# A two-layer streaming encoder on 8 cores: state stores, key staging, weight loads and output chunks moved in the even mixer

### What does this kernel compute?

```python
def even_mixer(h, w_in, b_f, conv_w, w_out, sconv_ctx, past):
    z = h @ w_in
    xa, gb, gc, q, k, v, fl = jnp.split(z, E_SPLITS, axis=-1)
    ca, new_sconv = causal_dwconv(gc * xa, sconv_ctx, conv_w)   # width 3
    ya = gb * ca
    logf = jax.nn.log_sigmoid(fl.astype(jnp.float32) + b_f.astype(jnp.float32))
    ...  # c = running sum of logf; 8 heads of 64, scores + c_q - c_k, causal softmax
    yb = yb.reshape(bsz, t, D_B)
    y = jnp.concatenate([ya, yb], axis=-1) @ w_out
    return y, k, v, logf, new_sconv
```

### What was edited?

- The short-conv states are written by one transfer from `sst`, 128 rows of 16 values, behind the transfers of head 0's maxima; before, each of the four channel groups had two stores of 128 rows of 2 values.
- `kst` has three tiles where it had two, and the waits of the copy into it reach back by three.
- The two weight groups `ewa` 8 and 9 are asked for after the cached values of the first pair of heads, and `ewo` 4 and 5 after those of the second pair; before, all four came ahead of the cached keys.
- Twelve output chunks, 0 to 5 of tile 0 and of tile 1, stand among the last head's steps, where it was 0 to 3 of tile 0.

```diff
@@ -94,7 +94,7 @@
 AHEAD = 3
 W_BANKS = (3, 6, 7)
 NQ = 6
-EARLY_OUT = 4
+EARLY_OUT = [(c, 0) for c in range(6)] + [(c, 1) for c in range(6)]
 
 
 def ends_block(s):
@@ -159,7 +159,8 @@
     at += [(s, 1, u) for s, u in paced(proj_units(2), 24, 98)]
     at += [(s, 1, u) for s, u in paced(value_units(1), 100, 148)]
     at += [(s, 1, u) for s, u in paced(proj_units(3), 130, 190)]
-    at += [(s, 1, u) for s, u in paced([("out", c, 0, 0) for c in range(EARLY_OUT)], 7 * NSTEP + 9, 8 * NSTEP - 2)]
+    at += [(s, 1, u) for s, u in paced([("out", c, t, 0) for c, t in EARLY_OUT[:6]], 7 * NSTEP + 6, 7 * NSTEP + 16)]
+    at += [(s, 1, u) for s, u in paced([("out", c, t, 0) for c, t in EARLY_OUT[6:]], 7 * NSTEP + 17, 8 * NSTEP)]
     at.sort(key=lambda x: x[:2])
     steps = [(h, s) for h in range(8) for s in range(NSTEP)]
     order = first_units() + [("qk", 0, s, 0) for s in range(AHEAD)]
@@ -309,8 +310,7 @@
     kT_o = dout("kT", [512, NT])
     v_o = dout("vv", [NT, 512])
     lf_o = dout("lf", [128, 136])
-    scp_o = dout("scp", [512, 2])
-    scs_o = dout("scs", [512, 2])
+    sst_o = dout("sst", [128, 16])
     cst_o = dout("cst", [128, 320])
     gv_o = dout("gv", [NS, 512])
     cpc = nc.dram_tensor("cpc", [2, 3, 128, 128], BF16, kind="Internal").ap()
@@ -415,7 +415,7 @@
         Qa = [qk_home[:, NT * 2 * (c - HELD):NT * (2 * (c - HELD) + 1)] for c in HOME]
         Ka = [qk_home[:, NT * (2 * (c - HELD) + 1):NT * (2 * (c - HELD) + 2)] for c in HOME]
         pT = [cv.bf16(512) for _ in range(4)]
-        kst = [cv.f32(416) for _ in range(2)]
+        kst = [cv.f32(416) for _ in range(3)]
         vst = [cv.f32(256) for _ in range(2)]
         mp = cv.f32(64).rearrange("p (t c) -> p t c", c=4)
         mps = cv.f32(8)
@@ -693,9 +693,10 @@
 
                 def tile_fn(t):
                     pe.wait_ge(*of("yb", 7, t))
-                    for c in range(EARLY_OUT if t == 0 else 0, DC):
-                        out_chunk(c, t, banks[count["y"] % 7])
-                        count["y"] += 1
+                    for c in range(DC):
+                        if (c, t) not in EARLY_OUT:
+                            out_chunk(c, t, banks[count["y"] % 7])
+                            count["y"] += 1
 
                 tail(2, tile_fn, lambda: ffn_first(1))
 
@@ -858,8 +859,10 @@
                                      kt == 0, ends_block(s) and kt == tiles[-1][0])
                         ins.then_inc(*sig(f"ps{wb}", *pv_key(h, s)))
                     elif kind == "out":
-                        if i == 0:
+                        if (i, j) == (0, 0):
                             out_begins()
+                        if (i, j) == (0, 1):
+                            pe.wait_ge(*of("yb", 7, 1))
                         out_chunk(i, j, wb)
                 even_out()
 
@@ -1179,7 +1182,7 @@
                             dst, name, src = Qa, "q", PS[wb]
                         else:
                             act.wait_ge(*of("kst", i, j))
-                            dst, name, src = Ka, "k", kst[(5 * i + j) % 2]
+                            dst, name, src = Ka, "k", kst[(5 * i + j) % 3]
                         for hh in range(2):
                             h = 2 * i + hh
                             if h >= NQ:
@@ -1460,7 +1463,7 @@
 
             def even_out():
                 def one(c, t):
-                    if t > 0 or c >= EARLY_OUT:
+                    if (c, t) not in EARLY_OUT:
                         out_sum(c, t)
 
                 tail(2, one, False, lambda: ffn_first(1))
@@ -1601,10 +1604,10 @@
                     if kind == "pk":
                         t0, n = TT[j]
                         dve.wait_ge(*of("pk", i, j))
-                        if nk >= 2:
-                            dve.wait_ge(*of("k out", nk - 2))
-                            dve.wait_ge(*of("k1", *divmod(nk - 2, 5)))
-                        dve.tensor_copy(out=kst[nk % 2][:, :n], in_=PS[wb][:, :n]).then_inc(*sig("kst", "kst", i, j))
+                        if nk >= 3:
+                            dve.wait_ge(*of("k out", nk - 3))
+                            dve.wait_ge(*of("k1", *divmod(nk - 3, 5)))
+                        dve.tensor_copy(out=kst[nk % 3][:, :n], in_=PS[wb][:, :n]).then_inc(*sig("kst", "kst", i, j))
                         nk += 1
                     elif kind == "v":
                         dve.wait_ge(*of("pval", i, j))
@@ -2051,7 +2054,6 @@
             clear_rows(4)
             clear_rows(5)
             pool.wait_ge(*of("aug1", 5, 1))
-            load(n_aug + 2, n_even)
 
             for f in range(15, 19):
                 pool.wait_ge(*of(*used_last(("wd", 0, f))))
@@ -2080,6 +2082,10 @@
                     pool.dma_start(out=cVb[:, :, 128 * hh:128 * hh + 64],
                                    in_=cv_in[pr].rearrange("p (j n) -> p j n", j=16)[:, :, 64 * hh:64 * hh + 64]).then_inc(
                         *dsig(f"pmv{2 + hh}", "load cv", pr, hh))
+                if pr == 0:
+                    load(n_aug + 2, n_aug + 4)
+                if pr == 1:
+                    load(n_aug + 4, n_even)
                 if pr == 2:
                     load(n_even, n_even + 4)
             n_ffn3 = items.index(("A", ("wgu", 3, 0)))
@@ -2144,13 +2150,6 @@
                 sp.dma_start(out=ub[:, 2 + SEQ:4 + SEQ], in_=ssc_in[cc * 128:(cc + 1) * 128, :]).then_inc(
                     *dsig(f"load_ssc{cc % 2}", "load ssc", cc))
 
-            def state_out(cc):
-                rs = slice(cc * 128, (cc + 1) * 128)
-                sp.wait_ge(*of("sst", cc, 1))
-                sp.dma_start(out=scp_o[rs, :], in_=sst[:, 4 * cc:4 * cc + 2]).then_inc(*dsig(f"scp_out{cc % 2}", "scp out", cc))
-                sp.dma_start(out=scs_o[rs, :], in_=sst[:, 4 * cc + 2:4 * cc + 4]).then_inc(
-                    *dsig(f"scs_out{cc % 2}", "scs out", cc))
-
             for t, (t0, n) in enumerate(TT):
                 sp.wait_ge(*of("res", 0, LG, DC - 1, t))
                 sp.dma_start(out=xe_d[:, 2:6, t0:t0 + n], in_=xT[:, 4:DC, t0:t0 + n]).then_inc(*dsig("mv2_5", "x put", t, 0))
@@ -2158,14 +2157,11 @@
             state_in(1)
             sp.dma_start(out=xe_d[:, 0:2, :], in_=xT[:, HELD:4, :]).then_inc(*dsig("mv1_2", "x put", 4, 1))
             sp.dma_start(out=flog[:, 128:256], in_=clf_in).then_inc(*dsig("mv4_6", "load plf"))
-            state_out(0)
             state_in(2)
             sp.wait_ge(*of("lf", 1))
             sp.dma_start(out=lf_o[:, 0:128], in_=flog[:, 0:128]).then_inc(*dsig("lf_out", "lf out", 0))
             sp.dma_start(out=lf_o[0:16, 128:136], in_=flog[0:16, 256:264]).then_inc(*dsig("lf_out", "lf out", 1))
-            state_out(1)
             state_in(3)
-            state_out(2)
             for w in range(2):
                 sp.wait_ge(*of("stage", w))
                 sp.dma_start(out=cpc[w].rearrange("k p t -> p k t"), in_=fstage[w].rearrange("p (k t) -> p k t", k=3)).then_inc(
@@ -2186,7 +2182,6 @@
                 sp.wait_ge(*of("cp out", k))
             forget_in(0)
             forget_in(1)
-            state_out(3)
             nk = 0
             for kind, i, j, k, _ in order:
                 if kind == "pq" and j == 0 and i > 0:
@@ -2201,8 +2196,8 @@
                 elif kind == "pk":
                     t0, n = TT[j]
                     sp.wait_ge(*of("kst", i, j))
-                    sp.dma_start(out=kT_o[i * 128:(i + 1) * 128, t0:t0 + n], in_=kst[nk % 2][:, :n]).then_inc(
-                        *dsig(f"k_out{nk % 2}", "k out", nk))
+                    sp.dma_start(out=kT_o[i * 128:(i + 1) * 128, t0:t0 + n], in_=kst[nk % 3][:, :n]).then_inc(
+                        *dsig(f"k_out{nk % 3}", "k out", nk))
                     nk += 1
                 elif kind == "v":
                     t0, n = TK[i]
@@ -2217,6 +2212,9 @@
                     sp.dma_start(out=Qa[i % NQ][96:97, 0:SEQ].rearrange("p (t q) -> p t q", t=16), in_=mT[0:16, :]).then_inc(
                         *dsig(f"m_in{i % 2}", "m in", i))
                     sp.dma_start(out=Qa[i % NQ][96:97, SEQ:NT], in_=mT[32:33, 0:NS]).then_inc(*dsig(f"ms_in{i % 2}", "ms in", i))
+                    if i == 0:
+                        sp.wait_ge(*of("sst", 3, 1))
+                        sp.dma_start(out=sst_o, in_=sst).then_inc(*dsig("sst_out", "sst out"))
                 elif kind == "qk" and i >= 2 and j == NSTEP - 1:
                     c = HOME[i % NQ]
                     sp.wait_ge(*of("s", i, NSTEP - 1))
...
```

More of the change, by code:

```diff
@@ L2406, in _post @@
     slf = st_("lf", lambda a: a[0:NS, 128:136])[None]
-    psc = st_("scp", lambda a: a.T)[None]
-    ssc_o = st_("scs", lambda a: a.T)[None]
+    psc = st_("sst", lambda a: a.reshape(128, 4, 4)[:, :, 0:2].transpose(2, 1, 0).reshape(2, 512))[None]
+    ssc_o = st_("sst", lambda a: a.reshape(128, 4, 4)[:, :, 2:4].transpose(2, 1, 0).reshape(2, 512))[None]
     tail_of = lambda a: a[:, 0:128].reshape(128, 4, 32)[:, :, 2:32]
```

### What does the profiler show before the change?

How to read it: one execution, slowest core, us unless ns; L and a number is a source line. 1 busy time by engine, 2 the same in 40 slices (tenths; PEclk the granted TensorE clock), 3 DMA queues, 4 the chain that set the end, 5 groups by cost and what they waited for, 6 DMA issues and landing times.

```text
span 2650.8 us, 46614 instructions; the slowest of 8 cores (2643.5 to 2650.8 us)
## 1 busy us (share of the span) xinstructions
PE 2573.4 (97%) x15779; PEld 1441.5 (54%) x15779; DVE 1232.3 (46%) x2266; ACT 765.3 (29%) x1457; POOL 273.5 (10%) x408
## 2 busy tenths in 40 slices
PE   6999999998999899999999999999999999999998
PEld 3555555555455455555555555555555555555554
DVE  4333242766777744424244442424376762423426
ACT  5111102324777843010113301010253451011013
POOL 2321201023000000000000000000001410000000
PEclk9999999999999999999999999999999999999998
DMA  6522314345034403130321213032272633132113
GB/s 161 93 50 53 65 22 71 104 45 99 22 60 85 79 17 60 25 56 17 60 41 25 45 25 56 17 52 46 62 201 64 180 76 53 20 61 36 25 33 129
DMA packets 113661, 165.07 MB, mean 62 GB/s; under 512 B 45504, under 2 KB 82912, under 8 KB 112544
## 3 DMA queue, kind: packets, MB, share of 16 engines
q0 software_dynamic: 51568, 95.19, 22.7%
q1 hardware_dynamic: 60720, 65.20, 7.9%
q10 hardware_dynamic: 1152, 1.70, 0.2%
HBM read 208.78 MB, written 39.15 MB: 94 GB/s over the span
## 4 chain that ended last, share of the span: by engine, by line
PE 91%; ACT 2%; DVE 2%; issue 2%; DMA 2%; POOL 1%; SPq 0%; ACTq 0%; DVEq 0%; POOLq 0%
PE ps L597 91%; DVE arena L1384 1%; ACT arena L1207 1%; DMA xT<-xT_in 0%; DMA vv<-arena 0%; POOL arena L1930 0%; ACT xT L1187 0%; DMA kT<-arena 0%; DVE arena L1622 0%; DMA yT<-arena 0%; ACT arena L1220 0%; DVE arena L1607 0%; DVE arena L1615 0%; ACT arena L1196 0%; ACT L1096 0%
## 5 line engine op out<-in xcount | busy, mean ns | idle before, releaser
L597 PE MATMUL ps<-arena,poolA 128*128 128x416 bf16 (+1 forms) x8480 | 1511.2, 339 | 10.4 <-DVE arena L1384 4.2
L597 PEld LDWEIGHTS ps<-arena,poolA 128*128 128x128 bf16 x8480 | 828.2, 98 | 667.3 <-issue 26.5
L597 PE MATMUL ps<-arena,poolB 128*128 128x416 bf16 (+2 forms) x4128 | 723.1, 333 | 0.8 <-ACT arena L1207 0.4
L1415 DVE TENSOR_TENSOR arena<-ps,arena 128x416 bf16<-128x416 f32 (+1 forms) x440 | 258.2, 588 | 931.4 <-PE ps L597 929.5
L1121 ACT ACTIVATE arena<-ps 128x416 bf16<-128x416 f32 (+1 forms) x440 | 226.2, 515 | 1400.7 <-PE ps L597 1392.1
L597 PEld LDWEIGHTS ps<-arena,poolB 128*128 128x128 bf16 x4128 | 394.6, 98 | 315.1 <-issue 10.5
L1432 DVE SCALAR_TENSOR_TENSOR xT<-ps,xT 128x416 f32<-128x416 f32 (+1 forms) x640 | 376.3, 588 | 206.4 <-PE ps L597 206.0
L597 PE MATMUL ps<-xT 128*128 128x128 bf16 (+3 forms) x848 | 192.3, 302 | 18.8 <-ACT arena L1207 6.8
L1979 POOL DMA_DIRECT2D poolA<-wgu x88 | 48.1, 548 | 1536.0 <-PE ps L597 1535.2
L1622 DVE TENSOR_REDUCE arena<-ps 128x1 f32<-128x512 f32 (+2 forms) x320 | 181.2, 606 | 30.8 <-PE ps L597 27.1
L1384 DVE SCALAR_TENSOR_TENSOR arena<-xT,pv_sb,arena 128x416 bf16<-128x416 f32 (+3 forms) x280 | 173.4, 651 | 45.0 <-ACT arena L1098 43.3
(11 more groups left out here) (157 smaller groups left out, 861.8 us busy)
## 6 DMA issues: line engine op xcount, KB each, us to landing
poolA<-wgu POOLq DMA_DIRECT2D x88, 512.0 KB, 6.2
poolB<-wd POOLq DMA_DIRECT2D x88, 256.0 KB, 10.3
xT<-xT_in SPq DMA_DIRECT2D x32, 208.0 KB, 12.6
yT<-arena SPq DMA_DIRECT2D x32, 208.0 KB, 2.1
xT<-x_even SPq DMA_DIRECT2D x6, 1032.0 KB, 7.2
toeplitz<-arena SPq DMA_DIRECT2D x32, 160.0 KB, 6.2
poolA<-ewa POOLq DMA_DIRECT2D x10, 512.0 KB, 7.1
xT<-toeplitz SPq DMA_DIRECT2D x4, 1280.0 KB, 20.1
```

What stands on the lines that cost most here:

```text
L597: return pe.matmul(out, lhsT=lhsT, rhs=rhs, start=start, stop=stop, skip_group_check=True)
L1415: dve.tensor_tensor(out=hT[gi % 2][:, fl, t0:t0 + m], in0=PS[2 + b][:, :m], in1=sg[b][:, :m], op=ALU.mult).then_inc(*sig("h", "h", i, f, t))
```

### What were the times without the change?

| | |
|---|---|
| median of 3 runs | 2657.69 us |
| profiled execution, its own time | 2652.31 us |
| span of its slowest core | 2650.8 us |
| TensorE matmul busy | 2573.4 us, 97% of the span |
| VectorE busy | 1232.3 us, 46% |
| ScalarE busy | 765.3 us, 29% |
| GpSimd busy | 273.5 us, 10% |
| chain that ended last, TensorE's share | 91% |
| TensorE busy from 600 to 700 us | 88.21 us |
| TensorE busy from 900 to 1000 us | 92.38 us |
| TensorE busy from 1200 to 1300 us | 100.00 us |

### What did the forecast say?

TensorE, busy 97% of the span, was taken to bound the kernel, so only its gaps and low-clock stretches could be won back. Start of attention 5.5 us plus last head 3.5 us gave 9 us: 2657.7 to about 2649 us, range 2641 to 2657.

### Did it help?

The edit hardly moved the run time (-0.22%).

The kernel after the change took 2650.57 us (median of 11 runs), the kernel before 2656.43 us on the same chip (11 runs): 5.9 us less, and a ratio of 0.9978 with a 95% interval of 0.9970 to 0.9987. The change is a small gain that stands clear of noise; 2649 us was forecast. Some runs of both kernels had one die at a lower clock and are left out of all ratios.

A forecast was written before the change was run, and what follows sets the result against it.

The forecast's parts named there:

- the 6 us: Start of attention: total gain counted from the moved state stores, the third key buffer and the weights put off.
- The key store behind tiny state stores: Start of attention: tiny state stores delay the key store; moving them and a third buffer return 3.46 us plus most clock loss.
- The third key tile: Start of attention: a third buffer, counted together with the moved state stores, to return TensorE's 3.46 us behind the third key copy.
- The later weights: Start of attention: putting off weight groups relieves full transfer engines (share 1.02), where TensorE idles 1.0 us in ten.
- less 0.5 us should the one larger state transfer delay a store of values: Start of attention: 0.5 us taken off the 6 us gain, in case the single state transfer holds up a value store.
- The last head: Last head: eight more chunks fill TensorE's gaps, 4.5 us back less about 1 us of new wait, net 3.5 us.
- gaps between the steps: Last head: 2.5 us of the 4.5 us back; TensorE idles 3.3 us in one window there.
- the gap at the end: Last head: 1.0 us of the 4.5 us back; TensorE idles 2.0 us in the second window.
- 1.0 us of clock: Last head: 1.0 us of the 4.5 us back, from the second window's clock of 0.86, which costs 1.4 us.
- new wait for the fetch of x: Last head: the first norm comes sooner than the last chunk of x, whose fetch takes 7.2 us; about 1 us lost.

### Why the forecast of 2649 us came out at 2650.6 us

The forecast was a gain of 9 us; 5.9 us were measured. The way and the range were right and so was the main mechanism, but every part of the sum came out smaller than counted, and one loss larger: at the start of attention 4.3 us of the 6 us, behind it a loss of 1.7 us instead of 0.5 us, and in the last head 2.8 us of the 3.5 us. That the time missed by 2 us only, where the gain missed by 3 us, is luck: the kernel before took 2656.4 us beside the kernel after, and not the 2657.7 us from which the forecast started.

**Main cause.** The gain comes from two places where TensorE stood idle. At the start of attention (from the first key store to head 0's maxima) the stretch fell from 48.4 us to 44.1 us, and it takes two edits together: the early state stores, 128 pieces of 8 bytes each, the last two of which stood right ahead of the key stores, taken away from there, and the weights asked for later. With the state stores moved alone the stretch took 46.3 us, with the weights alone 49.1 us, with both and two key tiles 44.3 us on all 8 cores. In and around the last head, eight more output chunks among the steps gave 2.8 us (2.6 us when done alone). Against them stand 1.7 us more between the maxima of heads 0 and 1. So -4.3 + 1.7 - 2.8 = -5.4 us, with 0.1 us more elsewhere in the mixer, which is 5.3 of the 5.9 us measured.

**The key store behind tiny state stores (forecast: 3.46 us of wait and 1.7 us of clock come back once they are moved and a third buffer is there).** Right in its mechanism, too large in its size. With the state stores moved alone, VectorE's wait for the key store was gone on all cores and the clock loss fell from 1.3 us to 0.2 us, but the stretch shortened by 2.1 us and not by 5.2 us, because part of the wait came back as waits for stores of values. With the whole change TensorE's idle time in the stretch fell from 8.3 us to 5.1 us (mean of 8 cores), and the loss at the lower clock level from 1.3 us to none. The forecast had read one core, whose stretch of 49.7 us was longer than the mean and fell by 5.5 us; three of the eight had lost nothing at the lower clock level. It was not bytes that held up the key store: the tiny packets took 9 ns each, and the data of the first key store had left the queue 1.6 to 2.4 us after its issue in the kernel before and 1.6 us in the kernel after. But with the tiny stores ahead of it that store was complete after 6.2 to 10.4 us, and without them after 1.9 to 2.2 us; the data of the second key store had left 4.5 us after the first was issued without them and 5.9 to 9.8 us with them. The Trainium skill, DMA: Bandwidth & Descriptors, says under Queues, rings and completion order that a store's semaphore is raised only once all earlier writes of that DMA engine have landed. The trace agrees: with the data gone after 2.4 us at most, completion came after 6.2 us or more. The Trainium skill, DMA: Bandwidth & Descriptors, Specifications, says that below 512 B a transfer is done by read-modify-write. That alone does not account for the late landing here: the one transfer in pieces of 64 bytes is below 512 B too, and it landed in 1.6 us. What makes the pieces of 8 bytes slow to land stays open.

**The third key tile.** The forecast counted it together with the states as what returns the wait. It returned nothing: the whole change without it took 2648.55 us against 2650.57 us, and the ratios to before, 0.9983 and 0.9978, overlap. Done alone it removed the wait on the store, and yet three of eight cores were held up, by up to 3.8 us, waiting for a signal of TensorE's matmuls that came late, and the stretch averaged 47.2 us.

**The later weights (forecast: about 1 us).** Undersized, and only right beside the other edit. Moved on top of the states they took another 2.0 us off the stretch (46.3 to 44.3 us): ScalarE's waits for stores of values in it fell from 5.5 us to 2.3 us (mean of 8 cores), and TensorE's waits behind ScalarE's copies of queries and keys from 4.2 us to 2.1 us. Moved alone they took nothing that shows beside the 0.9 us by which two kernels with the same start differ: the wait on the key store was still there and its low clock came on all eight cores.

**The step that failed: "less 0.5 us should the one larger state transfer delay a store of values".** The stretch behind head 0's maxima rose by 1.7 us (42.4 to 44.1 us). About 0.9 us of it is idle time of TensorE in the first 8 us, 0.6 us is the lower clock level (three of eight cores lose 1.7 us each), and 0.2 us comes with the third key tile. The transfer is not the reason for most of it: put a head later, the stretch was still 43.6 us. The rise is there in every kernel that lacks the early state stores, also with no other edit (44.0 us). In all of these SyncE pauses for 0.37 us ahead of a value store's issue there, and 0.6 to 1.1 us after that issue an 8 KB fetch of instructions shows on the queues; in none of the others does either happen at this place. That holds on 64 cores out of 64, but it is a coincidence shown and not a cause, as no run moved the fetch by itself.

**The last head (forecast: 2.5 us back from gaps between the steps, 1.0 us from the gap at the end, 1.0 us of clock, against 1 us of new wait for the fetch of x; net 3.5).** Net 2.8 us. Here are the rows of before and after on TensorE, core 7; before:

```profile
922.14 0.22 PE L597 MATMUL ps<-maskneg,ident_b 128*128 128x128 bf16 x1 [1.36 <-ACT arena L1207]
...
924.20 0.86 PE L597 MATMUL ps<-arena,poolA 128*128 128x416 bf16 x4 [0.59 <-issue]
...
928.83 0.38 PE L597 MATMUL ps<-xT 128*128 128x512 bf16 x1 [1.36 <-ACT arena L1207]
...
946.07 0.86 PE L597 MATMUL ps<-arena,poolA 128*128 128x416 bf16 x4 [1.56 <-DVE arena L1592]
...
947.64 1.59 PE L597 MATMUL ps<-arena,poolA 128*128 128x416 bf16 x4
```

after:

```profile
922.39 0.86 PE L597 MATMUL ps<-arena,poolA 128*128 128x416 bf16 x4 [1.64 <-DVE arena L1595]
...
954.99 0.86 PE L597 MATMUL ps<-arena,poolA 128*128 128x416 bf16 x4 [1.56 <-DVE arena L1595]
956.40 0.87 PE L597 MATMUL ps<-arena,poolA 128*128 128x416 bf16 x4
```

and VectorE's wait for the fetch of x, after:

```profile
958.36 0.59 DVE L1461 TENSOR_TENSOR xT<-ps,xT 128x416 f32<-128x416 f32 x1 [1.03 <-DMA xT<-x_even]
```

Three gaps between the steps went, 1.36 + 0.59 + 1.36 = 3.3 us, but a new wait of 1.64 us came, because the first chunk now stands so early that it waits for the head's first normalised block: net 1.7 us where 2.5 us was counted. The gap at the end, 1.56 us until VectorE has normalised the last block, stayed exactly as it was, since all moved chunks stand ahead of it; 1 us was counted for it. The clock loss behind it (four matmuls in 1.59 us where 0.87 us is normal) came on four of eight cores before, 1.7 us each, and on none after, so 0.85 us on average where 1.0 us was counted. The wait for the last chunk of x that was feared cost VectorE 1.03 us and TensorE nothing, because it ran on with the next chunks and the norm. These terms add up to 2.5 of the 2.8 us.

### What carries over to other kernels?

Small results in pieces of a few bytes should not stand on a queue right ahead of a store whose landing an engine waits for: write them once, in one transfer, at another place. When a stall has two candidates, test each edit alone and leave each out: here two edits brought nothing and half of it alone, and all of it together, and a third, which looked like the direct cure, brought nothing. Before filling a gap with moved work, look at what ends the gap: work from inside the list fills waits between steps and never the wait behind the last one.

### What did the runs show of the hardware beyond the forecast?

- 1 KB written in 128 pieces of 8 bytes took 3.5 to 13.1 us to land (kernel before, 8 cores), and 8 KB in 128 pieces of 64 bytes at another place 1.6 us on all 8 cores; put a head later, the same 8 KB took 2.5 to 3.0 us.
- With the pieces of 8 bytes just ahead, a store of 208 KB whose data had left the queue after 1.6 to 2.4 us was complete only after 6.2 to 10.4 us, and without them after 1.9 to 2.2 us.
- With them in flight a semaphore raised by TensorE's matmul was late too: in the kernel with the third tile alone its update is recorded 0.6, 2.2 and 3.8 us behind the end of the matmul on three cores, against 0.01 to 0.02 us on the 32 cores without them.
- The fall to the lower clock level came in portions: on each core it cost nothing, 1.71 us or 3.41 us in the start of attention, always behind a stretch in which TensorE idled. It made the same kernel's cores differ by 4.9 us in one stretch of 48 us.
- Taking stores out of SyncE's list went with a pause of SyncE of 0.37 us and a fetch of 8 KB of instructions 2.9 to 4.0 us behind head 0's maxima; in the other kernels the fetch comes 3.6 to 4.0 us ahead of them and the pause is missing, on all cores.
